# Every second late weight chunk is issued on ScalarE's DMA queue instead of SyncE's

**Profile.** The page is one execution under the profiler, slowest core; times in us unless marked ns, Lnnn a source line. Parts: engine busy times, 40 slices in busy tenths (PEclk is TensorE's granted clock), DMA queues, the critical chain, the costliest instruction groups (busy, mean ns, idle before and its releaser), DMA issues.

```text
span 390.5 us, 4149 instructions; the slowest of 8 cores (388.2 to 390.5 us)
## 1 busy us (share of the span) xinstructions
PE 314.2 (80%) x1710; PEld 164.1 (42%) x1710; DVE 112.9 (29%) x315; ACT 68.9 (18%) x148; POOL 4.0 (1%) x15
## 2 busy tenths in 40 slices
PE   0685989999699999997968999998555767786564
PEld 0644576568688473432314446642111112332222
DVE  1979345311333796002300130087000100100002
ACT  3942022220333004221130112010020000000002
POOL 1000000000000000002000000000000000000000
PEclk9998999999899999999999999899999899899998
DMA  7999999999999999999999999999999999999981
GB/s 197 290 337 341 340 341 328 347 337 345 346 334 340 342 333 328 337 347 337 339 350 344 330 341 323 352 342 343 319 344 332 341 341 326 355 342 329 336 285 35
DMA packets 19914, 126.87 MB, mean 325 GB/s; under 512 B 2620, under 2 KB 3582, under 8 KB 5176
## 3 DMA queue, kind: packets, MB, share of 16 engines
q1 hardware_dynamic: 19008, 125.49, 94.9%
q10 hardware_dynamic: 888, 1.12, 1.0%
HBM read 126.14 MB, written 0.46 MB: 324 GB/s over the span
## 4 chain that ended last, share of the span: by engine, by line
DMA 56%; PE 31%; DVE 9%; ACT 2%; SPq 1%; issue 1%; DVEq 0%; ACTq 0%
PE ps L314 14%; DMA ring<-in_w_kv 14%; DMA ring<-in_w_wo 14%; DMA ring<-in_w_wout 13%; DMA ring<-in_w_mg 12%; DMA x_raw<-in_x_own 4%; PE ps L329 2%; PE ps L330 2%; PE ps L331 2%; DVE w_lo L889 1%; DVE x_all L912 1%; DVE work L1062 1%; ACT x_all L679 1%; DVE stat L1061 1%; PE ps L615 1%; PE ps L637 1%
## 5 line engine op out<-in xcount | busy, mean ns | idle before, releaser
L314 PE MATMUL ps<-ring,x_own 128*64 128x512 f32 (+2 forms) x576 | 127.3, 582 | 13.0 <-DMA ring<-in_w_mg 11.1
L314 PEld LDWEIGHTS ps<-ring,x_own 128*64 128x64 f32 x576 | 40.9, 138 | 81.5 <-issue 56.9
L329 PE MATMUL ps<-x_hi,w_hi 128*128 128x288 f32 x144 | 45.9, 319 | 19.7 <-DVE x_lo L897 13.1
L330 PE MATMUL ps<-x_lo,w_hi 128*128 128x288 f32 x144 | 45.0, 312 | 0.0
L331 PE MATMUL ps<-x_hi,w_lo 128*128 128x288 f32 x144 | 45.0, 312 | 0.0
L329 PEld LDWEIGHTS ps<-x_hi,w_hi 128*128 128x128 f32 x144 | 29.6, 206 | 24.4 <-issue 19.5
L637 PE MATMUL ps<-ring,m_t 128*64 128x512 f32 (+1 forms) x180 | 29.7, 465 | 12.6 <-DMA ring<-in_w_wout 12.6
L664 ACT CAST w_hi<-ring 128x512 fp32r<-128x512 f32 x36 | 19.6, 617 | 69.9 <-DMA ring<-in_w_kv 62.4
L889 DVE TENSOR_TENSOR w_lo<-ring,w_hi 128x512 fp32r<-128x512 f32 x36 | 22.5, 687 | 30.2 <-ACT w_hi L664 30.2
L330 PEld LDWEIGHTS ps<-x_lo,w_hi 128*128 128x128 f32 x144 | 29.6, 205 | 0.0
L331 PEld LDWEIGHTS ps<-x_hi,w_lo 128*128 128x128 f32 x144 | 29.4, 204 | 0.0
(11 more groups left out here) (276 smaller groups left out, 247.5 us busy)
## 6 DMA issues: line engine op xcount, KB each, us to landing
ring<-in_w_mg SPq DMA_DIRECT2D x32, 1024.0 KB, 21.8
ring<-in_w_wo SPq DMA_DIRECT2D x16, 1024.0 KB, 26.6
ring<-in_w_wout SPq DMA_DIRECT2D x15, 1024.0 KB, 25.6
ring<-in_w_kv SPq DMA_DIRECT2D x9, 1024.0 KB, 23.6
ring<-in_w_iq SPq DMA_DIRECT2D x8, 1024.0 KB, 23.6
ring<-in_w_aq SPq DMA_DIRECT2D x8, 1024.0 KB, 21.5
ring<-in_w_ag SPq DMA_DIRECT2D x8, 1024.0 KB, 19.9
ring<-in_w_bg SPq DMA_DIRECT2D x8, 1024.0 KB, 14.2
```

What stands on the lines that cost most here:

```text
L314: last = nc.tensor.matmul(ps[64 * half:64 * half + 64, n % 2, 0:cols.stop - cols.start], x_own[:, k, :], w[:, i, cols], start=k == 0, stop ...
L329: nc.tensor.matmul(out, w_hi[:, k, :], x_hi[:, k, :], start=k == 0, stop=False)
L330: nc.tensor.matmul(out, w_hi[:, k, :], x_lo[:, k, :], start=False, stop=False)
```

**Old kernel.**

| what | value |
|---|---|
| time, median of 3 runs | 399.17 us (398.89 to 399.3) |
| span of the profiled execution, slowest core | 390.5 us (cores 388.2 to 390.5) |
| TensorE matmuls busy | 314.2 us, 80% |
| VectorE busy | 112.9 us, 29% |
| ScalarE busy | 68.9 us, 18% |
| moved by DMA | 126.87 MB, mean 325 GB/s |
| chain that ended last | DMA 56%, PE 31%, DVE 9% |
| `wo` chunks, issue to landing | 26.6 us (median of 16) |
| `wout` chunks, issue to landing | 25.6 us (median of 15) |

**Task.**

```
y_a = (o_a * silu(agate)) @ w_o_a        # o_a: attention with top-k keys
y_b = (o_b * silu(bgate)) @ w_o_b        # o_b: latent attention
g   = sigmoid(mg)
m   = g[..., :2048] * y_a + g[..., 2048:] * y_b
h   = h + m @ w_out
y   = rmsnorm(h, final_g)
```

**Modification.** From `wo` chunk 6 on (number 90), chunks 90, 92, ..., 118 are issued by ScalarE and 91, 93, ..., 117 by SyncE. Each is still issued only when its ring slot is free. ScalarE's issues stand between its other work: up to number 104 before the first copy into `m_t`, up to 110 before the second, the others after it.

```diff
+SHARED_FROM = NUMBER["wo", 6]
 ...
             for i, (name, c) in enumerate(ORDER):
+                if i >= SHARED_FROM and (i - SHARED_FROM) % 2 == 0:
+                    continue
 ...
             nc.scalar.activation(spare, own_var, ACT.Sqrt)
 
+            def fetch(until):
+
+                for i in range(act_chunk[0], until, 2):
+                    name, c = ORDER[i]
+                    src = d[f"w_{name}"][c]
+                    act.wait_ge(chunk_used, i - RING + 1)
+                    act.dma_start(ring[:, i % RING, 0:src.shape[1]], src).then_inc(landed[i % RING], 16)
+                    act_chunk[0] = i + 2
+
+            act_chunk = [SHARED_FROM]
             for group in range(2):
+                fetch((NUMBER["wo", 12], NUMBER["wout", 3])[group] + RING)
                 act.wait_ge(mt_ready, group + 1)
                 nc.scalar.activation(m_t[:, group, :, :, :].rearrange("p j h t -> p (j h t)"), ps[:, 4 + group, :], ACT.Copy,
                                      scale=0.25).then_inc(mt_copied, 1)
+            fetch(len(ORDER))
```

**Outcome.** The changed kernel took 404.31 us (median of 5 runs, 401.82 to 408.3) beside 399.3 us for the kernel before (median of 5 runs). The ratio of the two is 0.92% (95% interval 0.62% to 1.22%), about 3.7 us, and less than the two medians are apart (5.0 us). In some executions, whatever the kernel, the cores of one die show a lower granted clock and take a few per cent longer; ratios leave out the runs in which this is plain (here the one of 408.3 us), and comparisons by core use only cores whose mean granted clock was at least 0.93. The prediction was 400.1 us, in a range of 397.6 to 402.0 us.

The account below looks back on a forecast made before the run. The prediction took weight transfers at 337 to 342 GB/s to bound the kernel where the change acts. Plus 1.94 us at the end, minus about 1 us, made plus 0.9 us: 400.1 us, between 397.6 and 402.0 us.

Parts of the forecast that it names:

- The engines are never idle, so I expect the same rate: Chunks 90 to 118, about 26 MB: one queue already keeps the 16 engines busy, so the rate stays at 340 GB/s.
- The rival named: Chunks 90 to 118: engines better fed, rate up 3% to 350 GB/s, 2.3 us less, 397.8 us; chance of faster 0.27.
- Neighbours land together instead of apart; in the middle this costs nothing, at the end it does: Shared chunks: two land together instead of 3.15 us apart; mid-kernel free, 3.9 us of TensorE in 6.3 us; costly at the end.
- If the last two land close together, both 1.94 us stand behind the landing; plus 1.94 us: End of the output matrix, near 380 us: TensorE does two chunks after the landing instead of one, plus 1.94 us.
- Minus about 1 us as an allowance for evenness and an earlier last byte: End of the transfers, DMA share 0.67 from 376 to 380 us: engines finish more evenly, winning back about 1 us.

Follow-up runs that it names:

- first trace: The changed kernel as first measured against the kernel before, in its profiled execution: 404.31 us; median 404.31 us beside 399.3 us.
- second trace: The changed kernel, unaltered, timed and profiled once more beside the kernel before on another chip: 396.99 us against 392.75 us, ratio 1.0086.

**Why the prediction was right in direction and wrong in size.**

The main cause: with every second late chunk on a second queue, chunks needed later take bandwidth from the chunk needed next, so TensorE is starved first and ends with a backlog. On the slowest core of the changed kernel four chunks of matmuls (8.80 us) stood behind the last landing that TensorE waited for; in the kernel before it was one (1.94 us). That landing came 2.36 us earlier, so the net is 4.50 us on that core. The median times differ by 4.2 us on that chip (396.99 against 392.75 us; by the ratio 0.86%, 3.4 us), and the ratio of the first measurement makes 3.7 us (0.92% of 399.3 us). With the last eight chunks alone (numbers 111 to 118) put back on SyncE's queue in order, the loss was gone: 394.99 us beside 395.8 us for the kernel before, and one chunk stood behind the last wait again, on all eight cores.

The prediction was 0.9 us more, as 1.94 us for one more chunk behind the last wait less about 1 us. "The stretch" goes from TensorE's first matmul on chunk 84 to its first on chunk 115, as a mean over cores.

- "The engines are never idle, so I expect the same rate": right. The rate from 300 to 320 us was 341 GB/s against 342, and the transfers ended no later. The rival named, 3% more rate and a faster kernel, didn't happen. (Chunks 90 to 118 are 27.3 MB and 80 us at 340 GB/s, not 26 MB and 78 us; nothing hangs on the difference.) The Trainium skill, "DMA: Bandwidth & Descriptors", section "Rules for kernel authors", says that spreading transfers over issuing engines doesn't help bandwidth; the trace agrees.
- "Neighbours land together instead of apart; in the middle this costs nothing, at the end it does": right as to where. With the even chunks from 90 to 110 shared and the rest in order the stretch took 94.8 us, against 94.5 us before and 97.0 to 98.7 us with the whole change.
- "If the last two land close together, both 1.94 us stand behind the landing; plus 1.94 us": this step failed. It treated sharing as a swap within a pair. Half the rate for each queue was right (47.0% and 49.7% of the engines from 292 to 300 us), but the queues were not equally long: SyncE's held six chunks that weren't used yet, ScalarE's three. ScalarE's chunks were in flight for 16.5 us and SyncE's for 26.4 us at the median and 34.7 us at most (25.6 us and 26.8 us before). So ScalarE's chunks are there early, the one that TensorE waits for last is SyncE's, and the work left behind it was four chunks on the slowest core, three more than before and not one more. Over the sixteen cores of its two traces it was two chunks on four cores, four on nine and six on three.
- "Minus about 1 us as an allowance for evenness and an earlier last byte": the last wait did end earlier, by 2.36 us on the slowest core, but against a cost of 6.86 us and not of 1.94. Nor was it evenness: the engines ended at about the same time as before, and what landed earlier was the last chunk waited for, three chunks ahead of the last.
- Left out altogether: the clock. The four last chunks took 7.11 us on core 2 of that trace, where the granted clock was 1.00, and 8.80 us on core 5, where it was 0.77 to 0.80 from 376 to 384 us. So 1.7 us of the slowest core's loss is a lowered clock. In the first trace the slowest core took 8.58 us for its four chunks, and the other four cores that had four chunks left 7.11 to 7.16 us.

On the mean of the cores the stretch grew by 2.5 us in the changed kernel's second trace (97.0 against 94.5 us), on the slowest by 5.0 us (99.5 us), and the time follows the slowest.

What stays open: how much of ScalarE's lead comes from its first two chunks, issued at once when no other chunk was in its queue, and how much from the unequal queues afterwards. Holding each of ScalarE's issues back until four more chunks were used cut the loss in the stretch from at least 2.5 us to 0.9 us, but this changes both, and its time (ratio 1.0103, 0.9957 to 1.0248) was too uncertain to confirm it.

**What to carry to other kernels.**

Here the engines of the transfer stage were already busy, and a second queue added no bandwidth; it only chose which bytes come first, and a consumer that needs its chunks in order lost by that at the end. Ahead of such a change compare how many chunks wait in each queue, and set the work that will stand behind the last wait against how much earlier that wait ends; the time of the last byte alone doesn't tell. A starvation in mid-kernel can be free and the same one near the end not: with everything from chunk 90 on moved to the new queue, TensorE lost work for 20 us (28 matmuls instead of 52) and had it all back 20 us later.

**What the runs showed of the hardware.**

- Two queues on the same engines did not share by age of the request. From 292 to 300 us SyncE's took 47% to 53% of the engines on the eight cores and ScalarE's 48% to 50%, though on the core read SyncE's held twice as many chunks. ScalarE's landed 16.5 us after issue and SyncE's 26.4 us after, 34.7 us at most, at an unchanged total of about 340 GB/s.
- The granted clock of TensorE was lower after such gaps. After waits of 4.06 and 2.97 us a chunk of eight matmuls took 3.68 instead of 1.94 us, and the mean over 300 to 320 us was 0.58 where it had been 0.91, that is, much of that window was spent at 1.2 of 2.4 GHz. In mid-kernel this was hidden behind the transfers: with the last eight chunks back in order the mean was 0.59 there on the slowest core, and nothing was lost. Behind the last wait it was not (four chunks took 8.80 us on the slowest core, 7.11 us on another). The Trainium skill, "TensorE: Matmul & The Clock Gate", section "Part 1: The HAM clock gate (the "warmup" mystery)", says that an idle array falls back to the lower clock; the trace agrees. But the length of one wait did not decide it: in the changed kernel's first trace three cores waited 2.89 to 3.00 us and then did four chunks in 7.11 to 7.16 us, while the slowest waited 2.75 us and took 8.58 us.
- Holding ScalarE's issues back by four more chunks of use left the engines short on one core of eight: from 360 to 376 us a share of 0.92 and 295 GB/s on core 0, but 0.97 to 1.00 and 335 to 349 GB/s on the other seven.
